# A one-core mLSTM, FNet and mixture-of-experts layer: order of the first loads, of the first weight split and of one reload

**Trace summary.** How to read it: one execution, slowest core, us unless ns; L and a number is a source line. 1 busy time by engine, 2 the same in 40 slices (tenths; PEclk the granted TensorE clock), 3 DMA queues, 4 the chain that set the end, 5 groups by cost and what they waited for, 6 DMA issues and landing times.

```text
span 1106.1 us, 15753 instructions
## 1 busy us (share of the span) xinstructions
PE 1056.5 (96%) x5938; PEld 911.6 (82%) x5939; DVE 675.9 (61%) x950; ACT 481.4 (44%) x604; POOL 124.6 (11%) x136
## 2 busy tenths in 40 slices
PE   4999999999999999899999999979999999999996
PEld 3889989999999998577889988857888888878773
DVE  1568895521122112577766557568478888888887
ACT  1532112123243222223542120354468888888864
POOL 3000000000000000000002110010223223233220
PEclk9899999999999999999999999879999999999999
DMA  9765532212222252204430062364779999999974
GB/s 380 291 220 222 197 126 78 79 39 96 76 77 76 77 152 71 92 20 118 167 152 1 1 269 92 149 218 166 285 265 387 389 408 389 409 389 409 388 228 190
DMA packets 40672, 216.77 MB, mean 196 GB/s; under 512 B 3705, under 2 KB 16757, under 8 KB 28457
## 3 DMA queue, kind: packets, MB, share of 16 engines
q1 hardware_dynamic: 34200, 194.76, 45.4%
q0 software_dynamic: 5664, 19.09, 6.7%
q10 hardware_dynamic: 757, 2.20, 0.7%
HBM read 194.99 MB, written 21.05 MB: 195 GB/s over the span
## 4 chain that ended last, share of the span: by engine, by line
PE 71%; DMA 13%; DVE 7%; ACT 4%; issue 3%; DVEq 1%; ACTq 0%; SPq 0%
PE bank L1093 18%; PE bank L1095 18%; PE bank L1094 18%; DMA z<-w_down_rows 12%; PE bank L1260 2%; ACT d_hl L932 2%; DVE d_hl L2045 2%; PE bank L1274 2%; PE bank L1085 1%; PE bank L1276 1%; PE bank L1102 1%; PE bank L1190 1%; PE bank L1587 1%; DMA z<-b_ada 1%; PE bank L1577 1%
## 5 line engine op out<-in xcount | busy, mean ns | idle before, releaser
L1093 PE MATMUL bank<-hT_hi,w_hl 128*128 128x320 f32 x672 | 209.6, 312 | 1.5 <-DVE w_hl L1633 1.5
L1095 PE MATMUL bank<-hT_hi,w_hl 128*128 128x320 f32 x672 | 208.5, 310 | 0.0
L1094 PE MATMUL bank<-hT_lo,w_hl 128*128 128x320 f32 x672 | 208.5, 310 | 0.0
L1633 DVE TENSOR_TENSOR w_hl<-r,w_hl 128x1024 fp32r<-128x1024 f32 x50 | 60.8, 1223 | 140.3 <-ACT w_hl L758 140.3
L1093 PEld LDWEIGHTS bank<-hT_hi,w_hl 128*128 128x128 f32 x672 | 126.8, 189 | 7.2 <-issue 5.6
L1094 PEld LDWEIGHTS bank<-hT_lo,w_hl 128*128 128x128 f32 x672 | 126.8, 189 | 0.0
L1095 PEld LDWEIGHTS bank<-hT_hi,w_hl 128*128 128x128 f32 x672 | 126.7, 189 | 0.0
L758 ACT ACTIVATE w_hl<-r 128x1024 fp32r<-128x1024 f32 x50 | 52.0, 1052 | 88.7 <-PE bank L1095 88.7
L2045 DVE TENSOR_TENSOR g_hl<-z,g_hl 128x2048 fp32r<-128x2048 f32 x32 | 72.0, 2287 | 13.0 <-ACT g_hl L932 13.0
L2045 DVE TENSOR_TENSOR d_hl<-z,d_hl 128x2048 fp32r<-128x2048 f32 x30 | 67.4, 2288 | 18.4 <-ACT d_hl L932 18.3
L2045 DVE TENSOR_TENSOR u_hl<-z,u_hl 128x2048 fp32r<-128x2048 f32 x32 | 72.0, 2290 | 9.4 <-ACT u_hl L932 9.3
(11 more groups left out here) (385 smaller groups left out, 2326.3 us busy)
## 6 DMA issues: line engine op xcount, KB each, us to landing
z<-w_gate_rows SPq DMA_DIRECT2D x16, 2048.0 KB, 11.4
z<-w_up_rows SPq DMA_DIRECT2D x16, 2048.0 KB, 11.8
z<-w_down_rows SPq DMA_DIRECT2D x16, 2048.0 KB, 11.7
r<-w_in_blocks SPq DMA_DIRECT2D x26, 1024.0 KB, 4.7
z<-w_ada_blocks SPq DMA_DIRECT2D x8, 2048.0 KB, 7.9
r<-w_ada_blocks SPq DMA_DIRECT2D x4, 1024.0 KB, 9.7
r<-w_a SPq DMA_DIRECT2D x1, 4096.0 KB, 13.8
z<-w_out_halves SPq DMA_DIRECT2D x2, 2048.0 KB, 7.9
```

The costliest lines, as they stand in the source:

```text
L1093: MM(dst, sta(0), mov(0), start=start, stop=False)
L1094: MM(dst, sta(0), mov(1), start=False, stop=False)
L1095: return MM(dst, sta(1), mov(0), start=False, stop=stop)
L1633: V.tensor_tensor(w[:, f % 2, 1], raw[f // 2][:, :, (f % 2) * P:(f % 2 + 1) * P], w[:, f % 2, 0].bitcast(F32), ALU.subtract).then_inc(w_lo, 1)
```

**Old kernel.**

- median of 3 runs: 1104.47 us (1104.18 to 1111.49)
- the profiled execution, own time: 1108.05 us
- span of its trace: 1106.1 us
- PE busy: 1056.5 us (96%)
- DVE busy: 675.9 us (61%)
- ACT busy: 481.4 us (44%)
- chain that ended last: PE 71%, DMA 13%, DVE 7%, ACT 4%, issue 3%
- HBM traffic: 195 GB/s over the span

**Task.**

```python
mod = silu(cond) @ w_ada + b_ada                  # shift1, scale1, gate1, shift2, scale2, gate2; cond = c or c_ctx
h = x * (1 + scale1) + shift1
z = h @ w_in + b_in                               # q, k, v, o, u, g_a, g_b and the mLSTM gates
# branch A: bidirectional chunkwise mLSTM; branch B: 2-D DFT; both gated and merged
x = layer_norm(ALPHA * x + gate1 * (merged @ w_out))
h2 = x * (1 + scale2) + shift2
# router: softmax(h2 @ w_router + b_router), best of 4 groups, top 2 of its 4 experts
y = sum over 16 experts of combine[e] * ((silu(h2 @ w_gate[e]) * (h2 @ w_up[e])) @ w_down[e])
x = layer_norm(ALPHA * x + gate2 * y)
# also returned: the final mLSTM states of the context tokens (C, n, m) in both directions
```

**Modification.** The six small loads into `stack` on ACT's queue become one load of an array that the host has concatenated, at the head of the SyncE queue; the load of b_ada into `mod` stays on ACT's queue. The identity and two constant tiles are made ahead of GpSimd's first loads instead of behind them. Filler matmuls (`keep_clock`) are redistributed. On TensorE the product of the second half of the first `w_in` block moves behind the last small `w_ada` piece; on DVE the split of that block's first half moves ahead of the second group of modulation columns. On the SyncE queue the reload of keys and values moves ahead of the first expert's up weights.

```diff
--- before.py
+++ after.py
@@ -438,6 +438,7 @@
 
         @block.sync
         def _(sp):
+            sp.dma_start(stack, a["stack_rows"]).then_inc(stack_loaded, 16)
             def load_raw(src, blk, s):
                 sp.dma_start(raw[s].rearrange("p k n -> p (k n)"), src[bass.ds(blk, 1)].rearrange("b p n -> (b p) n")).then_inc(raw_full[s], 16)
 
@@ -561,16 +562,15 @@
             load_gate_up(0, which=(0,))
             for tt in range(NT):
                 if tt == NT - 1:
-
+                    sp.wait_ge(kv_stored, ONE_SEEN + 32)
+                    sp.wait_ge(h2_mid_stored, ONE_SEEN + 32)
+                    sp.wait_ge(h2_turned, 2 * 3)
+                    sp.dma_start(k_back, k_d).then_inc(kv_back, 16)
+                    sp.dma_start(v_back, v_d).then_inc(kv_back, 16)
                     sp.wait_ge(o_mm, 2 * NT)
                     load_gate_up(0, which=(1,))
                 sp.wait_ge(h2_ready, 2 * tt + 2)
                 sp.dma_start(h2_d[P + tt * P:P + (tt + 1) * P, :], h2[:, tt, :]).then_inc(h2_mid_stored if tt in (1, 2) else h2_stored, 16)
-            sp.wait_ge(kv_stored, ONE_SEEN + 32)
-            sp.wait_ge(h2_mid_stored, ONE_SEEN + 32)
-            sp.wait_ge(h2_turned, 2 * 3)
-            sp.dma_start(k_back, k_d).then_inc(kv_back, 16)
-            sp.dma_start(v_back, v_d).then_inc(kv_back, 16)
             load_down(0)
             for q in range(8):
                 h, d = q // 2, q % 2
@@ -615,6 +615,11 @@
                 ins.then_inc(pool_chain, 1)
                 pool.wait_ge(pool_chain, chain[0])
 
+            then(nc.gpsimd.memset(ident[:, :], 0.0))
+            nc.gpsimd.affine_select(out=ident[:, :], in_=ident[:, :], compare_op=ALU.not_equal, fill=1.0, base=0,
+                                    pattern=[[-1, P]], channel_multiplier=1).then_inc(pool_setup, 1)
+            nc.gpsimd.memset(ones[:, :], 1.0).then_inc(pool_setup, 1)
+            nc.gpsimd.memset(zeros[:, :], 0.0).then_inc(pool_setup, 1)
             nc.gpsimd.dma_start(wgate_raw[:, :, :], a["w_in_gates"].rearrange("p (k n) -> p k n", k=KT)).then_inc(misc_loaded, 16)
             then(nc.gpsimd.memset(gbias[:, :], 0.0))
             with nc.allow_non_contiguous_dma(reason="a few words"):
@@ -624,11 +629,6 @@
                         nc.gpsimd.dma_start(gbias[32 * d:32 * d + 4, kind:kind + 1], a["b_in"][0, c:c + 4].rearrange("(h o) -> h o", o=1)).then_inc(misc_loaded, 16)
                 for d in range(2):
                     nc.gpsimd.dma_start(m0_col[32 * d:32 * d + 4, :], a["state_m"][0, 0, d, :].rearrange("(h o) -> h o", o=1)).then_inc(misc_loaded, 16)
-            then(nc.gpsimd.memset(ident[:, :], 0.0))
-            nc.gpsimd.affine_select(out=ident[:, :], in_=ident[:, :], compare_op=ALU.not_equal, fill=1.0, base=0,
-                                    pattern=[[-1, P]], channel_multiplier=1).then_inc(pool_setup, 1)
-            nc.gpsimd.memset(ones[:, :], 1.0).then_inc(pool_setup, 1)
-            nc.gpsimd.memset(zeros[:, :], 0.0).then_inc(pool_setup, 1)
             then(nc.gpsimd.memset(mask_neg[:, :, :], 0.0))
             for d in range(2):
 
@@ -737,13 +737,6 @@
                 ins.then_inc(act_chain, 1)
                 act.wait_ge(act_chain, chain[0])
 
-            act.dma_start(stack[0:8, :], a["c"].rearrange("b (k p) -> (b k) p", p=P)).then_inc(stack_loaded, 16)
-            act.dma_start(stack[8:16, :], a["c_ctx"].rearrange("(k p) -> k p", p=P)).then_inc(stack_loaded, 16)
-            act.dma_start(stack[16:68, :], a["b_in"][0, 0:GATE_OFF].rearrange("(k p) -> k p", p=P)).then_inc(stack_loaded, 16)
-            act.dma_start(stack[68:76, :], a["g_head"][0, :].rearrange("(k p) -> k p", p=P)).then_inc(stack_loaded, 16)
-            act.dma_start(stack[76:92, :], a["state_n"].rearrange("a b d h (k p) -> (a b d h k) p", p=P)).then_inc(stack_loaded, 16)
-
-            act.dma_start(stack[92:108, :], a["b_ada"][0, 0:2 * D].rearrange("(k p) -> k p", p=P)).then_inc(stack_loaded, 16)
             act.dma_start(mod, a["b_ada"][0, :].partition_broadcast(2)).then_inc(stack_loaded, 16)
             act.wait_ge(cols_ready, 2)
             A(cond_pad[:, :, 0:2], cols[:, 0:16].rearrange("p (c k) -> p k c", c=2), ACT.Silu).then_inc(cond_ready, 1)
@@ -1085,7 +1078,7 @@
                 return nc.tensor.transpose(out, in_, ident[0:rows, 0:rows])
 
             pe.wait_ge(pool_setup, 2)
-            pe.wait_ge(stack_loaded, 112)
+            pe.wait_ge(stack_loaded, 32)
             turn(bank[7][:, 0:108], stack[:, :], 108).then_inc(cols_turned, 1)
 
             def three(dst, sta, mov, start, stop):
@@ -1122,8 +1115,9 @@
                     if half == 0 or s == 0:
                         if half == 1:
                             last.then_inc(ada_mm, 1)
-                        keep_clock(5)
+                        keep_clock(3)
             last.then_inc(ada_mm, 1)
+            keep_clock(2)
             pe.wait_ge(cols_ready, 3)
             pe.wait_ge(part_ready, PART_SEEN + 2)
             mod_columns(2, (0, 1), ((0, 0, range(4)), (1, 0, range(4)))).then_inc(cols_turned, 1)
@@ -1143,7 +1137,7 @@
                     last = three(bank[2 * f + half][:, 0:TH], lambda n: w_hl[:, f, n, k, :], lambda n: (hT_hi, hT_lo)[n][:, k, half * TH:(half + 1) * TH], k == 0, k == KT - 1)
                 return last
 
-            keep_clock(4)
+            keep_clock(5)
             end_tiled(0, 4)
             pe.wait_ge(wgate_lo, 1)
             gate_product(0)
@@ -1156,14 +1150,14 @@
             for half in range(2):
                 first_product(0, half, range(0, 4))
             end_tiled(2, 3)
-            pe.wait_ge(w_lo, 2)
-            first_product(1, 0, range(0, 4))
             end_tiled(3, 3).then_inc(ada_mm, 1)
             gate_product(4)
             gate_product(5)
             pe.wait_ge(part_ready, PART_SEEN + 4)
             mod_columns(5, (3, 3), ((0, 0, (6, 7)), (1, 256, (6, 7)))).then_inc(cols_turned, 1)
-            first_product(1, 1, range(0, 4))
+            pe.wait_ge(w_lo, 2)
+            for half in range(2):
+                first_product(1, half, range(0, 4))
             for f in range(2):
                 for half in range(2):
                     first_product(f, half, (4, 5))
@@ -1677,8 +1671,8 @@
             h_low(2)
             rows_of(3, 4, ada_part[2])
             h_low(3)
+            low(0, 0)
             mod_cols(4, 6, 2, 5)
-            low(0, 0)
             low(1, 1)
             prompts(4)
             prompts(5)
@@ -2266,6 +2260,8 @@
     arrays = {n: np.ascontiguousarray(inputs[n]) for n in _INS}
     arrays["w_b"] = np.ascontiguousarray(arrays["w_b"].reshape(1, NG, FD, D)[:, :, [*range(64), 64, *range(127, 64, -1)]].reshape(1, NG * FD, D))
     arrays["t128"], arrays["t512"] = dft_tables()
+    stack = [arrays.pop("c"), arrays.pop("c_ctx"), arrays["b_in"][0, 0:GATE_OFF], arrays.pop("g_head"), arrays.pop("state_n"), arrays["b_ada"][0, 0:2 * D]]
+    arrays["stack_rows"] = np.concatenate([n.reshape(-1, P) for n in stack])
 
     def by_partition(w, n):
         k = w.shape[-2] // P
```

**Outcome.** Change in run time: -0.84%.

| | before | after |
|---|---|---|
| median | 1106.51 us (4 runs, 1104.18 to 1111.49) | 1097.45 us (4 runs, 1095.57 to 1101.15) |
| span of the profiled execution | 1106.1 us | 1099.4 us |
| PE busy | 1056.5 us (96%) | 1060.6 us (96%) |
| chain that ended last | PE 71%, DMA 13%, DVE 7% | PE 68%, DMA 16%, DVE 9% |

The ratio of the times is 0.9916 (95% interval 0.9890 to 0.9943): 9.3 us of 1106.51 us, 6.3 to 12.2 by the interval. The kernel became faster, by less than 1%.

The account below looks back on a forecast made before the run. It took the start to hang on late small arrays, then on x and w_in arrival, and the routing on keys and values behind up weights: 1104.5 - 8.5 - 2 = 1094 us, range 1089.5 to 1099.5.

Parts of the forecast that it names:

- The small arrays hang behind the large loads: Kernel start: TensorE's first instruction waits until 12.61 us for the last small load; with one load ahead, about 4 us.
- The columns at 17 to 18 us: Kernel start: modulation columns ready at 17 to 18 us, held by the last w_ada half and the gate weights' split.
- The first w_in product at 27.5 to 29 us, bound by the arrival of x and w_in: Kernel start: once columns are early, x and w_in arrival bind; the product starts 8 to 9 us earlier than 36.81 us.
- 8.5 us from the start: Kernel start: the gain carried into the sum for the first w_in product starting 8 to 9 us earlier.
- TensorE is full from there on: After the first w_in product starts, TensorE has no more gaps, so 8.5 us of the earlier start is carried.
- 2 us from the earlier reload: Routing: values start some 0.8 us earlier, the 1.9 us key-sum product goes ahead; 2 us carried, inherited by expert weights.
- The rival way of the prediction: b_ada load stays slow, last row store holds routing longer than the reload, expert weights 3 us later: about 1107; slower 0.03.

**Why the prediction was right, and which of its terms was not.**

The main cause of the measured 9.3 us is the start of the kernel. With the changes at the start alone, and the reload left where it was, the kernel took 0.993 of the time of before (0.9902 to 0.9957), 7.7 us less; the whole change gave 0.9916, and 0.992 when it was run again. The prediction had 1094 us, with 8.5 of its 10.5 us from the start; 1097.45 us lies in its range, and a gain of less than 1% was the outcome that it held most likely (0.54). Of the 3.5 us between 1094 and 1097.45, 2.0 are the level of the kernel before, whose median over four runs is 1106.51 in place of the 1104.47 us over three. The other 1.4 are a gain of 9.1 us between the medians instead of 10.5. One term of the sum came out and the other did not; the range of 10 us was wide enough to hold the total either way.

**The small arrays hang behind the large loads: right.** TensorE's first instruction went from 12.61 to 4.35 us (forecast about 4). In the chain of the first 60 us, 8.61 us stood on the last small load before; after, the chain runs over the large loads instead. With the stacked load and the earlier identity alone, the first late w_ada product came at 53.64 us instead of 59.41, and the kernel took 0.9955 of the time (0.9933 to 0.9977). The Trainium skill, page "DMA: Bandwidth & Descriptors", section "Issuing engines are not separate DMA queues", says that transfers started by different engines run on the same 16 DMA engines and interleave; the trace agrees, since a load of 48 KB from ACT's otherwise light queue was in the chain for 8.61 us while SyncE's queue had megabytes under way.

**The columns at 17 to 18 us: 2 us too early.** This step took it that the four w_ada halves are in by about 13 us, at 429 GB/s from the outset. The fourth landed at about 15.5 us, since the transfers moved only 58, 153 and 262 GB/s in the second, third and fourth microsecond. Its product started at 15.61 us, and h began at 19.74 us. The prediction had the columns held by this last half and by the split of the gate weights. The half did hold them; the split was done by 15.2 us and held nothing.

**The first w_in product at 27.5 to 29 us, bound by the arrival of x and w_in: the time was hit, the bound half.** It started at 28.84 us. The first x had landed by about 18.7 us, ahead of h, and bound nothing. The first w_in block landed at about 26.0 us, and ACT, which had been busy with h without a gap, came free for its split at the same moment and started it at 26.06 us. So the late columns cost nothing more here, but that arrival and ACT's work met at one point was not forecast, and the hit is in part luck.

**8.5 us from the start: right in size, though its parts were not told apart.** The late w_ada product moved by 9.0 us (9.5 in the second profile). The loads alone moved it by 5.8 us, with a granted clock of 0.57 between 32 and 36 us. The order alone, the split of the first weight ahead of the second columns and the second half's product behind the last w_ada piece, moved it by 2.1 to 2.4 us against two other profiles of the old start at full clock (2.8 against the first), and gave a ratio of 0.9981 (0.9962 to 1.0001). The 1.51 us wait for the split went away in that run, and so did the stretch between 36 and 40 us in which TensorE had been granted 0.66 of its clock. "TensorE is full from there on" holds but for 0.64 us, in which it waited for the last small w_ada piece. The moved filler matmuls were never run alone, so their share is not known.

**2 us from the earlier reload: this term failed.** With the reload alone the ratio was 1.0021 (1.0000 to 1.0042). The prediction said that the values would start 0.8 us earlier and that the key sums would then go ahead of them. The key sums did (TensorE began them at 714.79 us, the values started at 716.45 us), but the values came no earlier: from the copy of the fourth token tile to the first value it took 9.52 to 10.47 us with the old order of the reload and 9.46 to 11.05 with the new one. The wait that was mis-sized is the one for the last row store. The prediction saw that the store would stand behind the up load, but not what that costs: in the four profiles with the old order it took 3.4 to 3.7 us from issue to landing, in the three with the new one 9.0, 7.4 and 8.9 us. The reload has to wait for the turns of the third token tile, and the whole train of 3.5 MB, with the store at its end, now leaves behind that: at 702.76 us, 0.49 us behind the start of ACT's copy of the third tile, where before the up load left 0.44 us ahead of it. When the up weights were moved behind the store, it took 2.9 us, DVE's wait for the counts fell from 3.3 to 0.95 us, and the ratio was 0.9981 (0.9959 to 1.0003). The section "Queues, rings and completion order" of the same page of the Trainium skill says that each DMA engine consumes descriptors of a queue in ring order; the two landing times of the store, 8.9 us behind the up weights and 2.9 us ahead of them, agree.

**What stays open.** Whether the moved reload is worth some tenths of a microsecond within the whole change. The traces say about 0.4 us on average from the fourth tile's copy to the counts (17.64 us in the four profiles with the old order, 17.26 in the three with the new one), with 2 us of spread inside either group, and the times can't resolve that.

**The rival way of the prediction (about 1107 us)** had three parts. The load of b_ada that stayed on ACT's queue was not slow: it and the stacked load were both there by 4.35 us. The last row store did take the place of the reload: with the new order the values waited 0.35 to 1.97 us for it, where they had waited 0.52 to 2.62 us for the reload. The expert weights came neither the forecast 2 us earlier nor the rival's 3 us later. The second expert's gate weights were issued at 743.44 us before and at 736.56 us after:

```profile
743.44 0.36 SPq L553 DMA_DIRECT2D z<-w_gate_rows  x1
```

```profile
736.56 0.36 SPq L554 DMA_DIRECT2D z<-w_gate_rows  x1
```

Those 6.9 us are less than the 9.0 us of the start. Counted from the copy of the fourth tile, the issue came 30.33 us later before and 31.16 after, and 30.5 us on average in the profiles of either order. So what the counts may have gained had not reached the next expert's weights.

**What to carry to other kernels.**

Small operands that the first instruction needs belong ahead of the bulk loads. Here the host also made one transfer of six; whether that or the place ahead of the bulk did it was not run apart. What they gain lasts until the next bulk arrival, so that is what bounds the size of the gain. When a transfer is moved forward in a queue, look for the last one that the same consumer waits for: if that one is still at the end of the same train of bytes, nothing has been won. And where a small store ends such a train, try the bulk that nobody needs yet behind it: here the store then landed in 2.9 in place of 8.9 us, though the time of the whole kernel (0.9981, 0.9959 to 1.0003) does not yet show it.

**What the runs showed of the hardware that was not expected.**

Executions of one and the same kernel differ by more than the smaller parts of this change. The whole change was profiled twice with spans of 1099.4 and 1091.0 us. Of these 8.4 us, 6.7 had come together by ACT's copy of the fourth token tile (705.40 and 698.71 us). A good part is the granted clock in the output products ahead of the routing, where TensorE was busy all the same; by estimate, 0.17 of 20 us or 3.4 us. In the first profile:

```profile
680.00:700.00 20.00, 19.50 (x95) 16.11 (x94) 11.67 (x20) 2.58 (x6) 0.00 (x0) 0.83 0.20 79
```

and about the same work in the second:

```profile
673.30:693.30 20.00, 19.50 (x109) 16.53 (x108) 14.73 (x26) 2.78 (x7) 0.00 (x0) 1.00 0.22 88
```

Within the first stretch the clock was at 0.50 between 686 and 688 us, that is at 1.2 of 2.4 GHz, in the midst of matmuls that follow each other closely, behind some 2 us of the router's transposes and small products. The same 19.50 us of busy time hold 95 matmuls in the one and 109 in the other. The same order of work stood at 1.00 in the second profile, and the runs do not show what made the difference. The router's last product took 1.96 us in one profile and 3.59 or 3.60 us in the seven others. A difference of 2 us in one stage is therefore not to be read from one pair of profiles here. Nor is it easily read from times: with a dozen runs of a kernel the intervals of the ratios were still 0.0039 to 0.0044 wide, that is 4 to 5 us.
